# Another scheme of seven products for the first products of a SwiGLU feed forward, chained through three PSUM banks

**Trace summary.** The page is one execution under the profiler, slowest core; times in us unless marked ns, Lnnn a source line. Parts: engine busy times, 40 slices in busy tenths (PEclk is TensorE's granted clock), DMA queues, the critical chain, the costliest instruction groups (busy, mean ns, idle before and its releaser), DMA issues.

```text
span 910.8 us, 16095 instructions; the slowest of 8 cores (908.9 to 910.8 us)
## 1 busy us (share of the span) xinstructions
PE 884.4 (97%) x4824; PEld 431.5 (47%) x4824; DVE 666.6 (73%) x859; ACT 414.6 (46%) x778; POOL 416.1 (46%) x399
## 2 busy tenths in 40 slices
PE   6899999999999999999999999999999999999995
PEld 5544445555454444444444444444444444444442
DVE  3659964586857577887969677677858867696897
ACT  4563634334454467745050452155045205657453
POOL 0045563457766710167051473166046405778212
PEclk9999999999999999999999999999999999999998
DMA  8949364174412599215323233032323302597633
GB/s 252 308 147 186 71 66 51 22 121 49 47 21 39 146 223 221 58 19 76 47 35 47 47 47 47 1 58 36 47 47 49 46 1 47 92 154 120 182 142 139
DMA packets 109571, 80.98 MB, mean 89 GB/s; under 512 B 60895, under 2 KB 92255, under 8 KB 109472
## 3 DMA queue, kind: packets, MB, share of 16 engines
q0 software_dynamic: 45536, 29.43, 24.9%
q1 hardware_dynamic: 63808, 50.27, 20.3%
q10 hardware_dynamic: 144, 0.26, 0.1%
HBM read 87.71 MB, written 9.50 MB: 107 GB/s over the span
## 4 chain that ended last, share of the span: by engine, by line
PE 80%; DVE 7%; issue 4%; SPq 3%; DMA 2%; ACT 2%; POOL 1%; DVEq 0%; POOLq 0%; ACTq 0%
PE psum L495 35%; PE psum L651 13%; PE psum L619 6%; PE psum L670 6%; PE psum L451 5%; PE psum L371 5%; PE psum L440 5%; DMA xin<-xp 2%; PE psum L593 2%; PE psum L363 1%; SPq L1812 1%; SPq L1808 1%; DVE pool_out L1110 1%; DVE x_res L1464 1%; DVE act_sb L1414 1%
## 5 line engine op out<-in xcount | busy, mean ns | idle before, releaser
L651 PE MATMUL psum<-wfo,act_sb 128*128 128x512 bf16 x704 | 153.4, 379 | 1.3 <-DVE x_res L1464 1.1
L1464 DVE TENSOR_TENSOR x_res<-psum,x_res 128x1024 f32<-128x1024 f32 x102 | 120.4, 1218 | 13.9 <-PE psum L651 13.5
L651 PEld LDWEIGHTS psum<-wfo,act_sb 128*128 128x128 bf16 x704 | 68.5, 98 | 85.2 <-issue 3.5
L371 PE MATMUL psum<-hnT,wres 128*128 128x512 bf16 (+1 forms) x640 | 101.1, 315 | 1.8 <-DMA hnT<-xn1b 0.8
L1713 POOL TENSOR_TENSOR sga<-sga,sga 128x512 f32<-128x512 f32 x11 | 14.4, 1312 | 189.1 <-ACT sga L930 189.1
L495 PE MATMUL psum<-hn,wcols 128*128 128x512 f16 x352 | 90.3, 379 | 0.0
L495 PE MATMUL psum<-sact,wpair 128*128 128x512 f16 x352 | 90.3, 379 | 0.0
L930 ACT ACTIVATE sga<-psum 128x512 f32<-128x512 f32 x22 | 13.1, 596 | 156.1 <-PE psum L495 156.1
L495 PE MATMUL psum<-hn,wpair 128*128 128x512 f16 x320 | 82.1, 379 | 0.0
L371 PEld LDWEIGHTS psum<-hnT,wres 128*128 128x128 bf16 x640 | 52.2, 98 | 47.8 <-issue 3.7
L619 PE MATMUL psum<-wo_sb,merged 128*128 128x512 bf16 x272 | 58.9, 379 | 0.0
(11 more groups left out here) (274 smaller groups left out, 1777.0 us busy)
## 6 DMA issues: line engine op xcount, KB each, us to landing
wpair<-w_ffn_in POOLq DMA_DIRECT2D x22, 512.0 KB, 7.4
xin<-xp SPq DMA_DIRECT2D x16, 512.0 KB, 14.1
x_res<-xp SPq DMA_DIRECT2D x16, 512.0 KB, 5.9
yp<-x_res SPq DMA_DIRECT2D x16, 512.0 KB, 2.6
wfo<-w_ffn_out POOLq DMA_DIRECT2D x4, 1024.0 KB, 10.1
wpair<-w_in POOLq DMA_DIRECT2D x6, 512.0 KB, 10.1
stgu<-w_in SPq DMA_DIRECT2D x4, 512.0 KB, 14.4
hview<-w_in SPq DMA_DIRECT2D x4, 512.0 KB, 18.9
```

What stands on the lines that cost most here:

```text
L371: i = e.matmul(out=psum[:, b, o0:o0 + n], lhsT=wres[:, k, UCOL[kind] + g * 128:UCOL[kind] + (g + 1) * 128], rhs=hx(k, c0, n), start=(k == ...
L651: i = e.matmul(out=psum[:, b + half, :], lhsT=act_sb[:, f % 4, t * 128:(t + 1) * 128] if t < LAST else actr[:, f % 8, :], rhs=wfo[:, k, ha ...
L1464: e.tensor_tensor(out=xg(t), in0=flat(ps.at[key]), in1=xg(t), op=ALU.add).then_inc(ps.gone[key][0], 1)
```

**Old kernel.**

| what | value |
|---|---|
| median of 3 runs | 916.22 us (912.9 to 916.36) |
| profiled execution, span of its slowest core | 910.8 us |
| spans of the 8 cores | 908.9 to 910.8 us |
| PE busy | 884.4 us, 97% |
| DVE busy | 666.6 us, 73% |
| ACT busy | 414.6 us, 46% |
| POOL busy | 416.1 us, 46% |
| granted TensorE clock, mean | 0.995 to 0.997 |
| chain that ended last: PE | 80% |
| chain: the seven products (L495) | 35% |
| chain: feed forward output (L651) | 13% |
| all waits of PE L651 for DVE x_res | 1.1 us |
| wait of PE L495 for DVE act_sb | 0.9 us |

**Task.**

```python
    hn = rmsnorm(x, g_ffn)
    gu = hn @ w_ffn_in                        # 1024 -> 2 x 2816
    x = x + (jax.nn.silu(gu[..., :D_FF]) * gu[..., D_FF:]) @ w_ffn_out
```

**Change tried.** The seven products of a unit become another set: four sums of token blocks in place of five, the last two built on the first ones, and four weight sums of 128x512 in place of one of 128x1024 and three of 128x512. A unit now fills three banks: `a` gets two groups, `c` two, `b` three. The third group of `b` (`fourth`) is issued inside the next unit, between that unit's groups `b` and `c`, or after tile 0 of the output product. ACT copies a bank out after `a`, `b`, `c` and after the second group of `b`, and its up unit holds all of the pair's SiLUs between the copies. Of the gate buffers only `x1` is double, where all four were; the up buffers number four. DVE's three combinations of a gate unit become two, its seven operations of an up unit six, one product of each pair and half is put off to the next one, and the weight sums are spread over the pair. All token sums of `p` 1 now stand behind the loop over the tiles. The core of the diff follows; removed lines stand in the functions printed above and are left out, and so are renamed semaphores, POOL's part of the combinations, which stays at three operations per unit, and the contents of `add_weights`.

```diff
+    ubufs, o = ring("ub", o, 4, [128, 512], F32)
...
+    gbufs = ring("sg", WO, 5, [128, 512], F32)[0]
...
+    xbufs = lambda i: (gbufs[i % 2], gbufs[2], gbufs[3], gbufs[4])
+    unit_bufs = lambda i, mat: ubufs if mat else xbufs(i)
...
+            a = take(("a", n), ps.one())
+            four(a, lambda k: w8[:, k, 0:128], lambda k: hn16[:, k, early(p)], True, False).then_inc(ps.fill[("a", n)][0], 1)
+            ps.first[("a", n)] = ps.fill[("a", n)]
+            if first:
+                e.wait_ge(asum, ASUM_END[p])
+            if p == 0:
+                e.wait_ge(wsum, 4 * s + 3)
+            b = take(("b", n), ps.one())
+            four(b, lambda k: t2[:, k, :], lambda k: sact[p][:, 4 + k, :], True, False).then_inc(ps.fill[("b", n)][0], 1)
+            ps.first[("b", n)] = ps.fill[("b", n)]
+            if before is not None:
+                fourth(*before)
+            c = take(("c", n), ps.one())
+            four(c, lambda k: t1[:, k, :], lambda k: sact[p][:, k, :], True, False).then_inc(ps.fill[("c", n)][0], 1)
+            ps.first[("c", n)] = ps.fill[("c", n)]
+            ps.more(("a", n), a)
+            e.wait_ge(copied, 4 * n + 1)
+            four(a, lambda k: w8[:, 4 + k, 0:128], lambda k: hn16[:, 4 + k, early(p)], False, True).then_inc(ps.fill[("a", n)][0], 1)
+            ps.more(("b", n), b)
+            if p == 0:
+                e.wait_ge(wsum, 4 * s + 4)
+            e.wait_ge(copied, 4 * n + 2)
+            four(b, lambda k: t3[:, k, :], lambda k: hn16[:, k, late(p)], False, False).then_inc(ps.fill[("b", n)][0], 1)
+            ps.second[("b", n)] = ps.fill[("b", n)]
+            ps.more(("c", n), c)
+            e.wait_ge(copied, 4 * n + 3)
+            four(c, lambda k: w8[:, 4 + k, 128:256], lambda k: sact[p][:, 8 + k, :], False, True).then_inc(ps.fill[("c", n)][0], 1)
+        def fourth(j, p, mat):
+            n = uof(j, p, mat)
+            b = ps.at[("b", n)]
+            ps.more(("b", n), b)
+            e.wait_ge(copied, 4 * n + 4)
+            four(b, lambda k: sums_of(j, mat)[2][:, k, :], lambda k: hn16[:, 4 + k, late(p)], False, True).then_inc(ps.fill[("b", n)][0], 1)
...
+                seven(j, 1, 1, (j, 1, 0))
+                last = (j, 1, 1)
...
+                if t == 0:
+                    fourth(*last)
...
         def gate_unit(j, p):
             n, i = uof(j, p, 0), 2 * j + p
...
+            x1, x5, x6, x67 = xbufs(i)
             if i >= 2:
...
+                e.wait_ge(actw, 3 * (i - 2) + 3)
+            copy(ps.first[("a", n)], n, "a", x1)
             if i == 0:
                 stat2(LAST)
...
+            if i:
+                e.wait_ge(actw, 3 * (i - 1) + 1)
+            copy(ps.first[("b", n)], n, "b", x6)
+            if i:
+                e.wait_ge(*ps.gone[("a", n - 1)])
+            copy(ps.first[("c", n)], n, "c", x5)
+            if i == 0:
+                scale2(LAST)
+            if i:
+                e.wait_ge(actw, 3 * (i - 1) + 2)
+            copy(ps.second[("b", n)], n, "b", x67)
+        def up_unit(j, p):
+            n, i = uof(j, p, 1), 2 * j + p
+            x1, x5, x6, x67 = xbufs(i)
+            u1, u5, u6, u67 = ubufs
+            if i:
+                e.wait_ge(actw, 3 * (i - 1) + 3)
+            copy(ps.first[("a", n)], n, "a", u1)
+            e.wait_ge(*ps.gone[("c", n - 1)])
+            silu_of(x6)
+            copy(ps.first[("b", n)], n, "b", u6)
+            e.wait_ge(comb, 3 * (n - 1) + 3)
+            e.wait_ge(*ps.fill[("a", n - 1)])
+            e.activation(out=x5[:, :], in_=psum[:, ps.at[("a", n - 1)], :], func=AF.Silu, scale=gtop).then_inc(ps.gone[("a", n - 1)][0], 1)
             if i:
                 e.wait_ge(comb, 3 * (n - 2) + 3)
...
+            copy(ps.first[("c", n)], n, "c", u5)
+            silu_of(x67)
+            e.wait_ge(*ps.gone[("b", n - 1)])
+            silu_of(x1)
+            copy(ps.second[("b", n)], n, "b", u67)
...
+            s1, s2, s4 = (sact[p][:, 4 * i:4 * i + 4, c0:c1] for i in range(3))
+            if which == "s1":
+                e.tensor_tensor(out=s1, in0=a21, in1=a22, op=ALU.add).then_inc(asum, 1)
+            if which == "s2":
+                e.wait_ge(asum, before + 1)
+                e.tensor_tensor(out=s2, in0=s1, in1=a11, op=ALU.subtract).then_inc(asum, 1)
+            if which == "s3":
+                e.wait_ge(asum, before + 1)
+                e.tensor_tensor(out=a21, in0=a11, in1=a21, op=ALU.subtract).then_inc(asum, 1)
+            if which == "s4":
                 e.wait_ge(asum, before + 3)
...
+                e.tensor_tensor(out=s4, in0=a12, in1=s2, op=ALU.subtract).then_inc(asum, 1)
+        SUMS = ("s1", "s3", "s2", "s4")
...
+            if 10 <= t < 14:
                 add_blocks(0, SUMS[t - 10])
...
+        for which in SUMS:
             add_blocks(1, which, 0, 384)
         weigh2(LAST)
         e.wait_ge(d_tr[1][3], 64)
...
+        for which in SUMS:
             add_blocks(1, which, 384, 512, 1)
...
+        def c12(n, x6):
+            e.wait_ge(comb, 3 * n + 1)
+            e.wait_ge(*ps.fill[("c", n)])
+            e.tensor_tensor(out=x6[:, :], in0=psum[:, ps.at[("c", n)], :], in1=x6[:, :], op=ALU.add).then_inc(ps.gone[("c", n)][0], 1)
+        def c21(n, x1):
             e.wait_ge(comb, 3 * n + 2)
...
+            e.wait_ge(*ps.fill[("b", n)])
+            e.tensor_tensor(out=x1[:, :], in0=psum[:, ps.at[("b", n)], :], in1=x1[:, :], op=ALU.add).then_inc(ps.gone[("b", n)][0], 1)
...
+        def products(j, p):
+            n, i = uof(j, p, 1), 2 * j + p
+            g1, g5, g6, g67 = xbufs(i)
+            u1, u5, u6, u67 = ubufs
+            e.wait_ge(*ps.gone[("a", n - 1)])
+            e.wait_ge(*ps.fill[("a", n)])
+            product(i, psum[:, ps.at[("a", n)], :], g5, 0, 0).then_inc(ps.gone[("a", n)][0], 1)
+            yield
+            c12(n, u6)
+            e.wait_ge(silu, 3 * i + 1)
+            e.wait_ge(*ps.gone[("c", n)])
+            product(i, u6[:, :], g6, 0, 1).then_inc(actw, 1)
+            e.wait_ge(silu, 3 * i + 2)
             e.wait_ge(comb, 3 * n + 3)
...
+            product(i, u67[:, :], g67, 1, 1).then_inc(actw, 1)
+        def product21(j, p):
             n, i = uof(j, p, 1), 2 * j + p
...
+            c21(n, ubufs[0])
+            e.wait_ge(silu, 3 * i + 3)
+            e.wait_ge(*ps.gone[("b", n)])
+            product(i, ubufs[0][:, :], xbufs(i)[0], 1, 0).then_inc(actw, 1)
...
         for part, js in enumerate(PARTS):
+            last = None
             for j in js:
...
+                for p in range(2):
+                    n = uof(j, p, 0)
+                    more = j + 1 < PAIRS
+                    if last is not None:
+                        product21(*last)
+                        if p == 0:
+                            add_weights(j, 1, 3)
+                        elif more:
+                            add_weights(j + 1, 0, 3)
+                    elif p == 0 and j:
+                        add_weights(j, 1, 3)
+                    c12(n, xbufs(2 * j + p)[2])
+                    if p == 0 and more:
+                        add_weights(j + 1, 0, 1)
+                        add_weights(j + 1, 0, 2)
+                    c21(n, xbufs(2 * j + p)[0])
+                    if p == 0 and more:
+                        add_weights(j + 1, 0, 4)
+                    if p == 1 and more:
+                        add_weights(j + 1, 1, 1)
+                    both = products(j, p)
+                    next(both)
+                    if p == 1 and more:
+                        add_weights(j + 1, 1, 2)
+                        add_weights(j + 1, 1, 4)
+                    for _ in both:
+                        pass
+                    if p == 0 and j == 0:
+                        rest(0)
+                    if p == 1 and more:
+                        rest(j + 1)
+                    last = (j, p)
             for t in range(NT):
                 key = ("fo", part, t)
                 if part:
```

More of the change, by code:

```diff
@@ L58 @@
 TAP = {(cc, sb): 4 * sb + cc + 1 for cc in range(4) for sb in range(5)}
-ASUM_END = [5, 14]
+ASUM_END = [4, 12]
 CAST_A = {("c", 0): 1, ("c", 1): 2, ("u", 0): 3, ("u", 1): 4, ("b", 0): 5, ("b", 1): 6, ("b", 2): 7, ("b", 3): 8}
@@ L81, in __init__ @@
         self.first = {}
+        self.second = {}
     def one(self):
@@ L234, in build_nc @@
     assert o == C0 + 12288
-    xn5_last, _ = ring("xn5_last", WO + 8192, 2, [128, D], F16)
+    xn5_last, _ = ring("xn5_last", WO + 10240, 2, [128, D], F16)
     xn5_of = lambda t: xn5[t % 4] if t < LAST - 1 else xn5_last[t - LAST + 1]
     sact = [sbt("sact%d" % p, C0 + 12288 * (1 - p), [128, 12, 512], F16)[0] for p in range(2)]
-    wset = [(sbt("wdiag%d" % i, C0 + 24576 + 3072 * i, [128, 4, 128], BF16)[0],
-             sbt("wcols%d" % i, C0 + 24576 + 3072 * i + 1024, [128, 8, 128], BF16)[0]) for i in range(3)]
+    wset = [ring("wt%d_" % i, C0 + 24576 + 3072 * i, 3, [128, 4, 128], BF16)[0] for i in range(3)]
     wpair, _ = ring("wpair", D0, 4, [128, 8, 256], BF16)
```

(114 more changed lines are left out.)

92 lines of the change are left out of this document (2 added, 90 removed).

**Effect.** Slower: a run takes 0.64% more time than it did.

The kernel after took 920.88 us (median of 5 runs, 919.06 to 1095.24), the kernel before 913.03 us beside it (5 runs, 912.03 to 916.36). The ratio is 1.0064, 95% interval 1.0045 to 1.0084: about 5.8 us slower. The median of 920.88 us counts all five runs; two of them (944.43 and 1095.24 us) fell into a disturbed state of the chip, in which some cores show a lower granted clock, and the ratio leaves them out. The profiled execution spans 917.5 us, 6.7 us more than the 910.8 of before; its eight cores lie between 914.4 and 917.5 us.

The account below looks back on a forecast made before the run. The prediction took PE to bound the feed forward, its work unchanged. A new stall of +3.2 us, old waits of -1.5 and output products of -0.7 gave +1.0 us on 916.2: 917 us, range 912.5 to 921.5.

Parts of the forecast that it names:

- PE's work stays and DVE's savings buy nothing: Feed forward: each unit keeps 28 matmuls of 512 columns, 0.86 us per group of four; what DVE loses lies in slack.
- No wait in the steady units: Steady feed forward units: PE never waits; at the tightest copy, bank c's, ACT may be late by 1 us.
- the strongest rival: Up units: copies of c come later, PE loses 0.3 us in each of 44, 929 us; slower by over 0.5%: 0.14.
- Half to one microsecond gained at two output products: Output products of the three-feature parts: 0.56 us is lost twice; DVE's shorter tail may return half to one us in all.
- A new stall of 3.2 us in the first up unit: Second group on b, wanted at 386.4, waits until 389.6 for a copy behind a SiLU and DVE's combination starting at 387.40.
- It swallows the old waits of 0.65 and 0.86 us: Start of the feed forward: the new 3.2 us stall absorbs PE's existing waits of 0.65 and 0.86 us.
- +3.2 - 1.5 - 0.7 = +1.0 us: Whole kernel: new stall +3.2, swallowed old waits -1.5, output products -0.7, giving +1.0 us on 916.2.
- The 917 us: Whole kernel: the time predicted after the change, +1.0 us on 916.2, range 912.5 to 921.5 us.
- The likeliest case: Whole kernel: time within 0.5% of the kernel before, chance 0.78; faster by over 0.5% 0.08, slower 0.14.

**Why the prediction was right in its place and too small in its size.**

The main cause: in the first up unit of the feed forward ACT copies PSUM bank `b` behind a SiLU that waits for a DVE combination, and DVE has token sums to finish first. PE stood still for 5.95 us there, and the half clock behind the wait cost 2.2 us more on the slowest core. With that one combination moved ahead of the last long token sum the kernel took 913.28 us, 0.9997 of the kernel before (0.9985 to 1.0009), where the change as made is at 1.0064 (1.0045 to 1.0084).

**PE's work stays and DVE's savings buy nothing: right.** PE is busy for 52.00 of 52 us in the steady stretch of both kernels, while DVE's busy time fell from 37.39 to 34.50 us.

**No wait in the steady units: right.** No wait of PE for a copy is in the trace after the first pair's first half; the 929 us of the strongest rival (0.3 us lost in each of 44 units) didn't come.

**Half to one microsecond gained at two output products: wrong there.** The profile puts 0.56 us of waiting before each of the two in the kernel before and 0.28 us now, but the time lost is the same. Before, 24 matmuls of 0.216 us start at 431.57 and the next one at 437.47, 0.7 us late; now 12 start at 439.62 and the next one at 442.91, 0.7 us late again, as a gap among the 12 takes the rest. Only at the last output products is something gained, 0.3 us: before, 128 matmuls took 824.92 - 796.95 = 27.97 us there, and such a stretch without a gap 27.63.

**A new stall of 3.2 us in the first up unit: the right place and chain, the wrong size.** This is the term that failed most. PE's delay is 391.72 - 385.60 = 6.1 us, and the difference has three parts:

- The DVE combination was taken to stand where it stood before, 387.40 - 376.00 = 11.4 us into the feed forward. It stands at 388.31 - 375.71 = 12.6 us, 1.2 us later. 0.9 us of this is the last long token sum, which takes 1.84 us and not the 0.95 us of the kernel before, as POOL now has its third sum (383.44 to 385.24) at that time; the other 0.3 us lie in the gaps between the sums; before, POOL's third sum waited for DVE itself and came at 388.23. The Trainium skill, "SBUF — State Buffer", section "SBUF: two separate sides", says that DVE with two SBUF inputs and GpSimd hold their shared port pair exclusively for a whole instruction. The trace agrees: the first sum, begun before POOL's, took 0.96 us, the next ones 1.84 to 2.02.
- ACT's table load of 1.28 us was left out. It was there before too, at 381.86, but PE didn't wait behind it; with one extra SiLU of one column that loads the table early, the wait fell from 5.95 to 4.60 us. The Trainium skill, "ScalarE: Activation LUTs", section "What ACT_TABLE_LOAD costs", gives 1283 ns for the load, as measured here, and a drain of 1380 ns with it; here the SiLU began 0.02 us after the load's end, so in this wait no drain was paid.
- PE reached the point 0.5 us sooner than forecast (385.6 - 375.7 = 9.9 us into the feed forward, not 10.4): the first gate unit has a group less (0.86 us), the one put off, and loses 0.4 us at a short wait for ACT that is new.

3.2 + 1.2 + 1.3 + 0.5 is 6.2 us, against 6.1 measured.

**The clock was not thought of.** Behind the wait the granted clock was at 0.50, 1.2 GHz, and PE needed 6.81 us for what had taken 4.40. With 24 matmuls whose result nobody reads put into the wait, the granted clock stayed at 1.00 and the same work took 4.60 us: 2.2 us came back, although the wait ended when it had (ratio 1.0040, 1.0025 to 1.0055). The Trainium skill, "TensorE: Matmul & The Clock Gate", Part 1, says: "the default state is throttled, and activity releases the throttle". The run with the 24 matmuls agrees: with PE active in the wait the clock did not fall.

**It swallows the old waits of 0.65 and 0.86 us: right.** Both are gone from the trace. Counted from start to start of the matmuls they cost 0.8 and 1.0 us.

So the sum read +3.2 - 1.5 - 0.7 = +1.0 us, and should have read +6.1 for the delay, +2.4 behind it, +0.4 for the new short wait in the first gate unit, -1.8 for the old waits and -0.4 at the output products (0.3 and twice 0.03), together +6.7 us, against 6.65 measured from the feed forward's start to its end. The 917 us also stood on 916.2 us for the kernel before; five runs of it gave 913.03. The time of 920.88 us is inside the range given, 912.5 to 921.5, near its upper end, but that is in part luck: the base was 3.2 us too high and the change 4.8 us too small, and the measured ratio on the base of 916.2 us would be 922.1 us, outside the range. The likeliest case (no difference above 0.5%) is not what the ratio shows.

**What to carry to other kernels.**

When a schedule change leaves PE's work as it is, look for the cost at the stage's first units, where the side engines still carry the work of the stage before; steady windows show none of it. For each operand that PE waits for, write down what stands ahead of it in the program of the engine that makes it, table loads included, and what that in turn waits for. A wait of PE can cost more than its length: here 2.2 us on the slowest core behind one of 5.95 us, and no fall of the clock behind one of 1.68, so it can pay to break it up or to fill it. Count what a wait costs from the start of one matmul to the start of the next: at the output products the profile's figure halved and the time lost did not change.

**What the runs showed of the hardware.**

- A wait of 1.68 us left the granted clock at 1.00 on all eight cores; waits of 4.60 and 5.95 us brought stretches of 0.50. One of 3.21 us, met when the copies were moved ahead, lowered it on seven cores and left one at 1.00. The stretch at 0.50 differs by core: behind the wait of 5.95 us the same work took 5.78 to 6.98 us, and 4.60 to 4.61 with the clock at 1.00.
- Two engines beside each other: a multiplication of 128x1024 f16 tiles on DVE took 0.68 us alone and 1.75 us beside a POOL sum. The delay reached the DMA transpose behind it: with the first up unit's copies moved ahead of the SiLUs, PE waited 3.21 us for the transpose of the tile that DVE had weighed late (917.72 us, ratio 1.0029, 1.0017 to 1.0041).
- The cores of one execution reach the feed forward at different times (374.45 to 376.27 us in the kernel after), which is why the runs above are compared by the way from its start and not by one core's span.
